# Attention queries rounded by GpSimd instead of ScalarE, and the first slab of the output projection taken by halves of the tokens

## The chip, the cores and the metric

The kernel runs on one core of a Trainium2 chip. A core has five engines that run their own instruction queues in order and meet only at semaphores: TensorE (PE, matrix products into PSUM), VectorE (DVE), ScalarE (ACT), GpSimd (POOL) and SyncE (SP, which issues DMAs). The metric is device time of one launch in microseconds (us); lower is better. The profile shows one execution.

## The reference

One inference step of a small two-layer network with 512 latent tokens and 128 context tokens of width 1024, all in float32. What matters here is the attention of each layer and the projection behind it:

```
def blocked_attention(q, k, v, sink=None):
    ...
    scale = HEAD_DIM ** -0.5
    def one_block(qi):
        s = jnp.einsum('bkgqd,bksd->bkgqs', qi, k, preferred_element_type=jnp.float32) * scale
        p = attn_probs(s, sink)
        return jnp.einsum('bkgqs,bksd->bkgqd', p.astype(v.dtype), v)
...
def even_mixer(h, w_in, conv_w, q_gain, k_gain, w_out, ctx_kv, rope):
    ...
    y = jnp.concatenate([ya, merge_heads(o)], axis=-1) @ w_out
```

There are 8 query heads and 2 key heads of 64 channels. Latent queries see 256 cached keys and the latent keys (all 512 in layer 0, a band of three blocks of 128 in layer 1, where a sink logit per head joins the softmax). Context queries see the context keys alone. Layer 1 has pooled channels where layer 0 has convolved ones; in both, attention output and the other 512 channels go through one output matrix of 1024 x 1024.

## The kernel before, in words

**Numbers as pairs.** TensorE multiplies rounded numbers (fp32r) fast, so each operand is kept as a rounded high part and a low part, the rest. A product of two such operands takes three matmuls (high by high, high by low, low by high). The high part is a cast; the low part is a subtraction.

**Attention by units.** Work is cut into ten units in each layer: units 0 to 7 are the eight heads for the 512 latent queries, units 8 and 9 the two key heads for the context. `units` (L459) runs the latent units for each engine: a loop of three turns with two units each, then units 6 and 7. For unit `u`, with `nu` the next one, the engines do this:

- ScalarE casts the unit's queries from `q` into `qA` (`q_hi`, L1369), two instructions of 64 x 512, one for each half of the partitions. `qA` has two buffers, used in turn by even and odd units. In the kernel before, the casts for `nu` stand in ScalarE's queue behind the first exponential of `u` (L1405).
- VectorE subtracts to get the low part `qB` (`q_lo`, L1820).
- TensorE multiplies queries with keys to find each query's greatest score (`max_scores`, L893, matmuls at L898), in four blocks. VectorE reduces each block (L1828) and keeps the four maxima (L1840 in layer 0, L1847 in layer 1).
- TensorE turns the maxima into a row (`turn_max`, L921) and ScalarE copies the row into `qB` (L1377), so that the scores come out with the maximum subtracted.
- TensorE computes the scores of six key tiles one after the other (`scores`, L934 and L937), ScalarE takes exponentials (`exps`, L1399), and TensorE multiplies with the values (`values`, L956; L953 is the sink). The four blocks of `max_scores` for `nu` are laid between key tiles 1 to 4 of `u`.
- ScalarE copies the result out of PSUM (L1420). VectorE normalises it (`out`, L1849: a reciprocal at L1853 and a product at L1855). GpSimd casts the result into `mix_hi` (L615) and subtracts to get `mix_lo` (L617).

**What sets the order.** All queues are written out by hand. VectorE's queue (L1863 to L1879) prepares units 0, 1 and 2 (low queries and maxima), then takes `out` of unit 0, the preparation of unit 3, `out` of unit 1, the preparation of unit 4 and so on; the semaphore `q_hi_done` tells it and TensorE that a unit's casts are finished. In unit 7 TensorE has the maxima of the context units instead (`max_context`, L905, matmuls at L911).

**Output projection.** Slab 0 of four (`slab` with `ready`, L725) takes the eight blocks of 128 input channels in the order 4 to 7, then 0 to 3, because channels 4 to 7 are not attention's. Before block 0 it waits for the attention output of the latent tokens (`out_kept`) and of the context tokens (`ctx_kept`). Each block has two output tiles, and each product is issued for tokens 0 to 319 and 320 to 639 in turn; the latter half holds the context tokens (512 to 639). A finished tile is added to the residual by VectorE (L1896), which frees the PSUM tile for the next slab.

Of the kernel before, what the change touches and what calls it, by code (L numbers as in the profile page):

```python
# [22 lines left out]
P = 128  # L23
# [5 lines left out]
HALF = TOK // 2  # L29
PAST = 256  # L30
HD = 64
# [26 lines left out]
UNITS = 10  # L58
# [88 lines left out]
def build(nc, xT_d, kept_d, mixer_d, route_d, iota_d, slots0_d, cond_d, condT_d, wsh_d, wmod_d, ws_d, y_d, newk_d, newv_d, rows_d, slots_d, gates_d):  # L147
    with ExitStack() as ctx:
# [273 lines left out]
        def unit_rows(u):  # L422

            g = u % 2
            return slice(g * HD, g * HD + HD), slice((1 - g) * HD, (1 - g) * HD + HD)
# [14 lines left out]
        def blocks(a):  # L440
            return a.rearrange("p (b n) -> p b n", b=4)

        def att_out(u):

            return tB(u % 2, 512)
# [13 lines left out]
        def units(eng, unit):  # L459

            with eng.Fori(0, 3) as i:
                unit(0, 1, i)
                unit(1, 2, i)
            unit(6, 7, 0)
            unit(7, None, 0)
# [88 lines left out]
        def _(pool):  # L554
# [30 lines left out]
            def attention(l):  # L585
                G = nc.gpsimd

                pool.wait_ge(tile_done, T_ATT[l])
                pool.wait_ge(mixer_in, 16)
                for g in range(2):  # L590
                    rows, others = unit_rows(g)
                    kc = mx("kc", l * PAST, PAST)[rows]
                    alone(G.tensor_copy(keysA[g][rows, 0:PAST], kc))
                    alone(G.tensor_tensor(keysA[g][others, 0:PAST], kc, keysA[g][rows, 0:PAST].bitcast(F32), ALU.subtract))
                    if g == 0:
                        if l == 1:
                            alone(G.tensor_copy(masks_r[:, 0], mx("mprev")))
                            alone(G.tensor_copy(masks_r[:, 1], mx("mnext")))
                        G.tensor_copy(ident_r[:], ident).then_inc(cached_ready, 1)
                    alone(G.tensor_copy(keysB[g][0:HD, 0:PAST], kc))  # L600
                    alone(G.memset(keysB[g][HD:HD + 1].bitcast(F32), -1.0))
                    alone(G.memset(vals[g][:, :, others], 1.0))
                    alone(G.tensor_copy(vals[g][:, 0:PAST // P, rows],
                                        mx("vc", l * PAST, PAST).rearrange("p (t n) -> p t n", n=P)[:, :, rows]))
                    alone(G.memset(den_row[HD:HD + 1, g, others], 1.0))

                    G.memset(den_row[HD:HD + 1, g, rows], 0.0).then_inc(out_kept, 1)
                    pool.wait_ge(out_kept, (CTX_UNITS + 2) * l + g + 1)
                pool.wait_ge(cached_ready, l + 1)

                def unit(u, nu, i):
                    n, out = UNITS * l + u + 1, blocks(att_out(u)[unit_rows(u)[0]])
                    pool.wait_ge(out_ready, i * 2 + n)
                    pool.wait_ge(out_kept, i * 2 + ((CTX_UNITS + 2) * l + u + 2))
                    G.tensor_copy(unit_mix(mix_hi, u, i), out).then_inc(out_hi_done, 1)  # L615
                    pool.wait_ge(out_hi_done, i * 2 + (CTX_UNITS * l + u + 1))
                    G.tensor_tensor(unit_mix(mix_lo, u, i), out, unit_mix(mix_hi, u, i).bitcast(F32), ALU.subtract  # L617
                                    ).then_inc(out_kept, 1)

                units(pool, unit)  # L620

            load_mods(1, 9)
# [83 lines left out]
        def _(pe):  # L706
# [16 lines left out]
            def slab(s, t, b_hi, b_lo, n=TOK, kk=KT, it=0, sstep=0, tstep=0, ready=None, order=range(KT), late=None, hook=None):  # L723

                if ready is not None:  # L725

                    outs = [tile_slot(t + c, it, tstep) for c in range(2)]
                    pe.wait_ge(w_lo_done, s + 1)
                    for n_k, kt in enumerate(order):
                        ready(kt)  # L730
                        for c in range(2):
                            w = (slice(None), kt, slice(c * P, c * P + P))
                            ins = three(outs[c], w_hi[s % 2][w], w_lo[s % 2][w], b_hi[:, kt], b_lo[:, kt], n_k == 0, n_k == kk - 1, n)
                            if n_k == kk - 1:
                                ins.then_inc(tile_done, 1)
                    return
                for c in range(2):
                    out = tile_slot(t + c, it, tstep)
                    if c == 0:
                        pe.wait_ge(w_hi_done, it * sstep + (s + 1))  # L740
                        pe.wait_ge(w_lo_done, it * sstep + (s + 1))
                    for kt in range(kk):
                        if late is not None and c == 0 and kt >= kk - 2:
                            pe.wait_ge(prod_lo, late - kk + kt + 1)
                        w = (slice(None), kt, slice(c * P, c * P + P))
                        ins = three(out, w_hi[s % 2][w], w_lo[s % 2][w], b_hi[:, kt], b_lo[:, kt], kt == 0, kt == kk - 1, n)
                        if kt == kk - 1:
                            ins.then_inc(tile_done, 1)
                        if hook is not None and kt in (kk // 2 - 1, kk - 1):
                            hook(c, int(kt == kk - 1))  # L750
# [247 lines left out]
            def project_out(l):  # L998
                if l == 0:
                    pe.wait_ge(prod_lo, P_FFN)  # L1000
                else:
                    pe.wait_ge(pm_free, M_NORM[3])

                def attended(kt):
                    if kt == 0:
                        pe.wait_ge(out_kept, (CTX_UNITS + 2) * (l + 1))
                        pe.wait_ge(ctx_kept, l + 1)


                slab(S_OUT[l], T_OUT[l], mix_hi, mix_lo, ready=attended, order=(4, 5, 6, 7, 0, 1, 2, 3))  # L1010
                for n in range(1, 4):
                    slab(S_OUT[l] + n, T_OUT[l] + 2 * n, mix_hi, mix_lo)

# [209 lines left out]
        def _(act):  # L1223
# [120 lines left out]
            def qk_norm(l):  # L1344
                act.wait_ge(tile_done, T_ATT[l])
                act.wait_ge(rotated, 5 * l + 3)

                def key_hi(g):

                    rows, _ = unit_rows(g)  # L1350
                    A(keysA[g][rows, PAST:KEYS], k[rows], ACT.Copy).then_inc(k_hi_done, 1)

                key_hi(0)
                q_hi(l, 0, 0)
                key_hi(1)
                for g in range(2):
                    last = A(keysB[g][0:HD, PAST:KEYS], k[unit_rows(g)[0]], ACT.Copy)
                last.then_inc(key_rows_in, 1)
                act.wait_ge(pm_done, M_V[l] + 1)
                for g in range(2):  # L1360
                    rows, _ = unit_rows(g)
                    last = A(vals[g][:, PAST // P:, rows], pm[:, 0:TOK].rearrange("p (t n) -> p t n", n=P)[:, :, rows], ACT.Copy)
                last.then_inc(pm_free, 1)

                act.dma_start(newk_d[l], k[:, LAT:TOK]).then_inc(kv_out, 16)
                taken(act, T_IN[l] + 2 * S_QKV[l] + 5)
                act.dma_start(newv_d[l], v[:, LAT:TOK]).then_inc(kv_out, 16)

            def q_hi(l, u, i):  # L1369
                for half_rows in (slice(0, HD), slice(HD, P)):  # L1370
                    A(blocks(q_top(u)[half_rows]), unit_q(u, i), ACT.Copy).then_inc(q_hi_done, 1)

            def attention(l):
# [28 lines left out]
                def unit(u, nu, i):  # L1402
                    for k in range(len(attn_tiles(l, u))):
                        exps(u, k, i)
                        if nu is not None and k == 0:  # L1405
                            q_hi(l, nu, i)
                        if nu is None and k in (0, 2):
                            q_hi(l, CTX_UNITS + k // 2, 0)
                        if nu is None and k == 4:
                            max_row(CTX_UNITS, 0)  # L1410
                    if nu is not None:
                        max_row(nu, i)
                    else:
                        sink_row(CTX_UNITS, 0)
                        max_row(CTX_UNITS + 1, 0)

                    last = key_step(l, u, len(attn_tiles(l, u)) - 1)
                    act.wait_ge(values_done, i * 12 + (last + 1))
                    act.wait_ge(out_kept, i * 2 + ((CTX_UNITS + 2) * l + u + 1))
                    A(att_out(u), po, ACT.Copy).then_inc(po_free, 1)  # L1420
# [930 lines left out]
```

## Time and profile before

| | |
|---|---|
| median of 3 runs | 1701.59 us (1700.77 to 1703.06) |
| the profiled execution | 1700.75 us, span 1699.0 us |
| granted TensorE clock, mean of the span | 0.962 of full speed |
| TensorE matmuls busy | 1598.0 us (94%) |
| VectorE busy | 1140.1 us (67%) |
| ScalarE busy | 676.5 us (40%) |
| GpSimd busy | 223.8 us (13%) |

A row of the timeline reads: start, duration, engine, line, operation, output <- inputs, count, and in brackets the engine's idle time before it with what ended it. A start counts from the beginning of the span. Matmuls are pipelined, so their ends are modelled. The chain of waits is followed back from the last instruction, and shows at each moment what the end of the program hung on.

### The profile page before, as it was taken

What the parts mean: (1) busy time and instruction counts of PE and PEld (TensorE: products, weight loads), DVE (VectorE), ACT (ScalarE), POOL (GpSimd) and SP (SyncE); (2) the same over time, 40 slices, a digit from 0 to 9 for tenths busy, and PEclk for the clock granted to TensorE, in tenths of its full rate; (3) what the DMA queues carried; (4) which work ended last, traced back from release to release, by engine and by line L of the source; (5) the groups of instructions that cost most, each with busy time, mean ns of one, the idle gap of its engine ahead of it and who ended that gap; (6) DMA issues with size and microseconds to landing.
All of it is one profiled execution on the core that took longest, in us unless ns stands there. A gap on an engine that the chain in (4) does not pass through costs nothing.

```text
span 1699.0 us, 27179 instructions
## 1 busy us (share of the span) xinstructions
PE 1598.0 (94%) x10297; PEld 1464.4 (86%) x10297; DVE 1140.1 (67%) x1637; ACT 676.5 (40%) x907; POOL 223.8 (13%) x246
## 2 busy tenths in 40 slices
PE   6999889989999999999989899988899999999996
PEld 2999744989999999999889665967899999999986
DVE  5877578875456566656766467435677777878885
ACT  3312355233211221122333445234565566565563
POOL 0000111320000000000400111213011011011020
PEclk9999899989999999999899799988999999999998
DMA  9443000324334444444221000115776676577594
GB/s 375 166 149 128 32 0 1 125 75 137 105 138 149 146 143 160 149 149 146 91 75 50 29 0 1 68 56 204 262 261 220 230 259 225 207 236 262 206 345 151
DMA packets 45150, 251.04 MB, mean 148 GB/s; under 512 B 5612, under 2 KB 6396, under 8 KB 23200
## 3 DMA queue, kind: packets, MB, share of 16 engines
q1 hardware_dynamic: 28160, 192.16, 31.3%
q0 software_dynamic: 16352, 57.76, 10.8%
q8 instruction: 42, 0.69, 0.2%
q10 hardware_dynamic: 576, 0.26, 0.1%
q14 instruction: 20, 0.16, 0.0%
HBM read 237.01 MB, written 13.22 MB: 147 GB/s over the span
## 4 chain that ended last, share of the span: by engine, by line
PE 80%; DVE 7%; issue 5%; ACT 4%; DMA 2%; POOL 1%; SPq 0%; ACTq 0%; DVEq 0%; POOLq 0%
PE pp L720 45%; PE pp L1167 8%; PE popr L956 4%; PE pp L1168 4%; PE pm L720 3%; PE pp L898 2%; PE popr L720 1%; PE pp L1088 1%; ACT w_hi L1487 1%; DVE w_lo L1942 1%; PE pp L1171 1%; DMA xT<-in_xT 1%; DMA raw<-in_ws 1%; PE pm L934 1%; DVE dump L1631 1%
## 5 line engine op out<-in xcount | busy, mean ns | idle before, releaser
L720 PE MATMUL pp<-h_hi,w_hi 128*128 128x320 f32 x1152 | 271.4, 317 | 11.7 <-DVE h_lo L1690 10.4
L720 PE MATMUL pp<-h_lo,w_hi 128*128 128x320 f32 x1152 | 265.5, 312 | 0.0
L720 PE MATMUL pp<-h_hi,w_lo 128*128 128x320 f32 x1152 | 264.9, 311 | 0.0
L1167 PE MATMUL pp<-g_hl,w_hi 128*128 128x384 f32 x784 | 233.0, 359 | 5.8 <-DVE tmpA L2140 3.6
L720 PEld LDWEIGHTS pp<-h_hi,w_hi 128*128 128x128 f32 x1152 | 195.6, 191 | 18.4 <-issue 16.1
L1942 DVE TENSOR_TENSOR w_lo<-raw,w_hi 128x2048 fp32r<-128x2048 f32 x81 | 185.2, 2287 | 36.4 <-ACT w_hi L1487 36.2
L1615 DVE TENSOR_TENSOR w_lo<-raw,w_hi 128x2048 fp32r<-128x2048 f32 x56 | 128.8, 2300 | 107.5 <-ACT w_hi L1231 107.5
L1168 PE MATMUL pp<-g_hl,w_lo 128*128 128x192 f32 x784 | 198.1, 253 | 0.0
L720 PEld LDWEIGHTS pp<-h_lo,w_hi 128*128 128x128 f32 x1152 | 195.9, 191 | 0.0
L720 PEld LDWEIGHTS pp<-h_hi,w_lo 128*128 128x128 f32 x1152 | 195.5, 190 | 0.0
L1231 ACT ACTIVATE w_hi<-raw 128x2048 fp32r<-128x2048 f32 x56 | 106.9, 1910 | 190.6 <-PE pp L720 190.6
L1631 DVE SCALAR_TENSOR_TENSOR dump<-modraw,scond 128x1024 f32<-128x1024 f32 x128 | 168.5, 1316 | 9.8 <-DVE dump L1631 4.5
L1487 ACT ACTIVATE w_hi<-raw 128x2048 fp32r<-128x2048 f32 x81 | 153.8, 1908 | 18.6 <-DMA raw<-in_ws 13.6
L1167 PEld LDWEIGHTS pp<-g_hl,w_hi 128*128 128x128 f32 x784 | 149.6, 191 | 6.2 <-DVE w_lo L1942 3.9
L1168 PEld LDWEIGHTS pp<-g_hl,w_lo 128*128 128x128 f32 x784 | 151.4, 193 | 0.0
L582 POOL DMA_DIRECT2D modraw<-in_wmod x78 | 41.6, 534 | 564.4 <-DVE dump L1631 448.8
L956 PE MATMUL popr<-probs,vals 128*128 128x512 f32 (+2 forms) x200 | 104.2, 605 | 5.7 <-ACT probs L1399 5.7
L1896 DVE SCALAR_TENSOR_TENSOR xT<-pp,modv,xT 128x320 f32<-128x320 f32 (+2 forms) x120 | 45.1, 432 | 72.5 <-PE pp L720 72.5
L1828 DVE TENSOR_REDUCE rowmax<-pp 128x1 f32<-128x768 f32 (+2 forms) x64 | 54.5, 856 | 45.1 <-PE pp L901 23.9
L1399 ACT ACTIVATE probs<-pm 128x512 f32<-128x512 f32 (+2 forms) x100 | 54.4, 546 | 71.6 <-PE pm L939 41.1
L1942 DVE TENSOR_TENSOR w_lo<-scond,w_hi 128x2048 fp32r<-128x2048 f32 x27 | 61.8, 2288 | 29.7 <-ACT w_hi L1487 29.7
L720 PE MATMUL pp<-fh_hi,w_hi 128*128 128x320 f32 x352 | 80.3, 309 | 0.1
(324 smaller groups left out, 3141.0 us busy)
## 6 DMA issues: line engine op xcount, KB each, us to landing
raw<-in_ws SPq DMA_DIRECT2D x137, 1024.0 KB, 4.9
modraw<-in_wmod POOLq DMA_DIRECT2D x80, 512.0 KB, 3.5
scond<-in_ws SPq DMA_DIRECT2D x27, 1024.0 KB, 4.9
mod_first<-in_wmod SPq DMA_DIRECT2D x4, 1024.0 KB, 15.9
out_y<-tok SPq DMA_DIRECT2D x7, 512.0 KB, 5.7
mod_first<-in_wsh SPq DMA_DIRECT2D x3, 1024.0 KB, 11.8
xT<-in_xT SPq DMA_DIRECT2D x2, 1280.0 KB, 18.7
token_rows<-tok SPq DMA_DIRECT2D x5, 512.0 KB, 3.0
```

The costliest lines, as they stand in the source:

```text
L720: ins = mm(out[:, at_bank(lo, hi)], x, y[:, lo:hi], start=f, stop=end)
L956: mm(out[:, at], vals[u % 2][:, t], probs[x % 3][:, at], start=k == 0 and l == 0, stop=k == len(tiles) - 1).then_inc(values_done, 1)
L1167: ins = mm(out, w_hi[c % 3][a], both, start=kt == 0, stop=False)
L1168: mm(out[:, 0:CAP], w_lo[c % 3][a], g_hl[:, kt, 0], start=False, stop=False)
L1231: A(w_hi[s % 2][:], raw[s % 2][:], ACT.Copy).then_inc(w_hi_done, 1)
L1399: A(probs[x % 3][:, b0 * P:b1 * P], pm[:, x % 2 * 512 + b0 * P:x % 2 * 512 + b1 * P], ACT.Exp, scale=SCALE).then_inc(exp_done, 1)
L1487: A(w_hi[c0 % 3][:], raw[c0 % 4][:], ACT.Copy).then_inc(w_hi_done, 1)
L1615: V.tensor_tensor(w_lo[s % 2][:], raw[s % 2][:], w_hi[s % 2][:].bitcast(F32), ALU.subtract).then_inc(w_lo_done, 1)
L1631: V.scalar_tensor_tensor((dump if prod is None else prod)[:], w, 1.0, scond[:, x], ALU.mult, ALU.mult, accum_out=modv[:, bass.ds(at + n, 1 ...
L1828: V.tensor_reduce(rowmax[:, u % 2, b:b + 1], pp[t % 2][:, 0:n], AX, ALU.max).then_inc(tile_free[t % 2], 1)
L1896: last = V.scalar_tensor_tensor(xT[:, d, a:b], pp[t % 2][:, at_bank(a, b)], modv[:, gate + d, x:x + 1], xT[:, d, a:b], ALU.mult, ALU.add)
L1942: V.tensor_tensor(w_lo[c0 % 3][:], raw[c0 % 4][:], w_hi[c0 % 3][:].bitcast(F32), ALU.subtract).then_inc(w_lo_done, 1)
```

## The change

ScalarE keeps the casts of units 0 and 1, both now before its attention loop. GpSimd takes those of units 2 to 9: in its step for unit `u` it waits until TensorE has finished the scores of `u` (so that `qA` is free), casts the queries of unit `u + 2`, and then goes on with the output of unit `u`. In the step of unit 6 it casts for units 8 and 9. Slab 0 of the output projection runs all eight blocks for tokens 0 to 319 first, then all eight for tokens 320 to 639; only the second pass waits for the context tokens.

```
@@ gpsimd, attention(l) @@
+                def split_queries(u, i):
+                    for half_rows in (slice(0, HD), slice(HD, P)):
+                        G.tensor_copy(blocks(q_top(u)[half_rows]), unit_q(u, i)).then_inc(q_hi_done, 1)
+
                 def unit(u, nu, i):
+                    if u < CTX_UNITS - 1:
+                        pool.wait_ge(scores_done, i * 12 + key_step(l, u, len(attn_tiles(l, u)) - 1) + 1)
+                        split_queries(u + 2, i)
+                    if u == CTX_UNITS - 2:
+                        split_queries(u + 3, i)
                     n, out = UNITS * l + u + 1, blocks(att_out(u)[unit_rows(u)[0]])
                     pool.wait_ge(out_ready, i * 2 + n)
...
+                pool.wait_ge(q_hi_done, 2 * (UNITS * l + 2))
                 units(pool, unit)
@@ tensor, project_out(l) @@
-                def attended(kt):
-                    if kt == 0:
-                        pe.wait_ge(out_kept, (CTX_UNITS + 2) * (l + 1))
-                        pe.wait_ge(ctx_kept, l + 1)
-                slab(S_OUT[l], T_OUT[l], mix_hi, mix_lo, ready=attended, order=(4, 5, 6, 7, 0, 1, 2, 3))
+                s, t = S_OUT[l], T_OUT[l]
+                outs = [tile_slot(t + c, 0, 0) for c in range(2)]
+                pe.wait_ge(w_lo_done, s + 1)
+                for h in range(2):
+                    at = slice(h * HALF, (h + 1) * HALF)
+                    for kt in (4, 5, 6, 7, 0, 1, 2, 3):
+                        if kt == 0:
+                            pe.wait_ge(out_kept, (CTX_UNITS + 2) * (l + 1))
+                            if h:
+                                pe.wait_ge(ctx_kept, l + 1)
+                        for c in range(2):
+                            w, out = (slice(None), kt, slice(c * P, c * P + P)), outs[c][:, at_bank(at.start, at.stop)]
+                            mm(out, w_hi[s % 2][w], mix_hi[:, kt, at], start=kt == 4, stop=False)
+                            mm(out, w_hi[s % 2][w], mix_lo[:, kt, at], start=False, stop=False)
+                            ins = mm(out, w_lo[s % 2][w], mix_hi[:, kt, at], start=False, stop=kt == 3)
+                            if h and kt == 3:
+                                ins.then_inc(tile_done, 1)
@@ scalar, qk_norm(l) @@
                 last.then_inc(pm_free, 1)
+                q_hi(l, 1, 0)
@@ scalar, attention(l), unit(u, nu, i) @@
                         exps(u, k, i)
-                        if nu is not None and k == 0:
-                            q_hi(l, nu, i)
-                        if nu is None and k in (0, 2):
-                            q_hi(l, CTX_UNITS + k // 2, 0)
```

GpSimd's queue before, in one turn of the attention loop of layer 0 (two units; `mix_hi` and `mix_lo` are the output's parts, `tmpB` the normalised output; register instructions carry the waits):

```order
L614 REGISTER_ALU [waits out_ready]
L615 ISA [waits out_kept]
L615 COPY mix_hi<-tmpB 64x512
L617 REGISTER_ALU [waits out_hi_done]
L617 TENSOR_TENSOR mix_lo<-tmpB,mix_hi 64x512
L614 REGISTER_ALU [waits out_ready]
L615 ISA [waits out_kept]
L615 COPY mix_hi<-tmpB 64x512
L617 REGISTER_ALU [waits out_hi_done]
L617 TENSOR_TENSOR mix_lo<-tmpB,mix_hi 64x512
```

The same turn now (`qA<-q` are the query casts):

```order
L614 ISA [waits scores_done]
L614 COPY qA<-q 64x512 x2
L623 ISA
L624 REGISTER_ALU [waits out_ready]
L625 ISA [waits out_kept]
L625 COPY mix_hi<-tmpB 64x512
L627 REGISTER_ALU [waits out_hi_done]
L627 TENSOR_TENSOR mix_lo<-tmpB,mix_hi 64x512
L618 REGISTER_ALU
L614 ISA [waits scores_done]
L614 COPY qA<-q 64x512 x2
```

The casts for the unit two ahead stand in front of the output of the unit itself and behind the output of the unit before it.

GpSimd's queue now, behind the loop of layer 0, for units 6 and 7 (`q_over_k` is the query buffer of unit 9):

```order
L614 CAST qA<-q 64x512 [waits scores_done]
L614 CAST qA<-q 64x512
L614 CAST q_over_k<-q 64x512 x2
L625 CAST mix_hi<-tmpB 64x512 [waits out_kept,out_ready]
L627 TENSOR_TENSOR mix_lo<-tmpB,mix_hi 64x512 [waits out_hi_done]
L625 CAST mix_hi<-tmpB 64x512 [waits out_kept,out_ready]
L627 TENSOR_TENSOR mix_lo<-tmpB,mix_hi 64x512 [waits out_hi_done]
```

Here four casts came in front of the outputs of units 6 and 7, which stood alone before.

## Rows read from the trace of the kernel before

**Rows 1.** The page, part 1: busy time of each engine, share, instructions.

```profile
PE 1598.0 (94%) x10297; PEld 1464.4 (86%) x10297; DVE 1140.1 (67%) x1637; ACT 676.5 (40%) x907; POOL 223.8 (13%) x246
```

**Rows 2.** Busy time by stretch (length, engines, granted clock, DMA): both attention stages.

```profile
200.40:297.30 96.90, 89.08 (x300) 49.01 (x301) 68.50 (x65) 54.45 (x90) 14.19 (x14) 0.96 0.00 0
958.00:1066.00 108.00, 102.09 (x452) 65.61 (x453) 65.06 (x75) 54.69 (x103) 16.14 (x16) 0.90 0.00 0
```

**Rows 3.** Timeline, layer 0, unit 1: start, duration, instruction, idle before.

```profile
214.16 1.28 ACT L1371 ACTIVATE qA<-q 64x512 fp32r x2
...
215.57 0.61 PE L898 MATMUL pp<-keysA,qA 128*128 128x512 f32 x2 [0.26 <-ACT qA L1371]
```

**Rows 4.** Timeline, layer 0, from unit 1 to unit 2.

```profile
222.33 0.17 DVE L1840 CAST rowmax_r<-rowmax 128x4 fp32r<-128x4 f32 x1
...
225.92 0.68 DVE L1855 TENSOR_TENSOR tmpB<-tmpB,spread 64x512 f32<-64x512 f32 x1
...
226.45 1.13 PE L956 MATMUL popr<-probs,vals 128*128 128x512 f32 x2 [1.65 <-ACT probs L1399]
226.86 0.61 POOL L615 CAST mix_hi<-tmpB 64x512 f32 x1 [28.38 <-DVE tmpB L1855]
227.64 1.28 POOL L617 TENSOR_TENSOR mix_lo<-tmpB,mix_hi 64x512 f32 x1 [0.17 <-POOL mix_hi L615]
...
227.83 0.61 PE L898 MATMUL pp<-keysA,qA 128*128 128x512 f32 x2 [0.25 <-ACT qA L1371]
```

**Rows 5.** Line L615, GpSimd's casts: ns min/median/max, first and last start, shapes.

```profile
L615 POOL CAST mix_hi<-tmpB x16: 603/610/1083, 226.9 to 1064.5; 64x512 f32 x12, 64x512 fp32r<-64x512 f32 x4
```

**Rows 6.** Timeline, layer 0, later units: maxima matmuls and kept maxima.

```profile
234.56 0.17 DVE L1840 CAST rowmax_r<-rowmax 128x4 fp32r<-128x4 f32 x1
...
250.98 1.26 PE L898 MATMUL pp<-keysA,qA 128*128 128x512 f32 x2
...
258.82 0.17 DVE L1840 CAST rowmax_r<-rowmax 128x4 fp32r<-128x4 f32 x1
...
280.51 0.17 DVE L1840 CAST rowmax_r<-rowmax 128x4 fp32r<-128x4 f32 x1
```

**Rows 7.** Timeline, layer 1: the same two instructions.

```profile
983.37 0.16 DVE L1847 TENSOR_TENSOR rowmax_r<-rowmax,sink 128x4 fp32r<-128x4 f32 x1
...
999.57 0.67 PE L898 MATMUL pp<-keysA,qA 128*128 128x256 f32 x3
...
1006.67 0.16 DVE L1847 TENSOR_TENSOR rowmax_r<-rowmax,sink 128x4 fp32r<-128x4 f32 x1
...
1024.49 1.12 PE L898 MATMUL pp<-keysA,qA 128*128 128x256 f32 x3
...
1033.23 0.16 DVE L1847 TENSOR_TENSOR rowmax_r<-rowmax,sink 128x4 fp32r<-128x4 f32 x1
...
1044.65 0.16 DVE L1847 TENSOR_TENSOR rowmax_r<-rowmax,sink 128x4 fp32r<-128x4 f32 x1
```

**Rows 8.** Busy time by stretch, around a stop of TensorE in layer 0.

```profile
247.90:249.60 1.70, 0.02 (x2) 0.01 (x1) 1.67 (x2) 1.66 (x3) 0.00 (x0) 1.00 0.00 0
249.60:253.00 3.40, 3.40 (x7) 2.03 (x8) 2.32 (x3) 1.82 (x3) 1.87 (x2) 0.51 0.00 0
```

**Rows 9.** Timeline, ScalarE in layer 0 ahead of the loop.

```profile
199.87 0.58 ACT L1377 ACTIVATE qB<-popr 1x512 fp32r<-1x512 f32 x1 [2.74 <-PE popr L921]
```

**Rows 10.** Timeline, unit 7 of both layers: context maxima, their turning.

```profile
290.97 0.41 PE L921 MATMUL popr<-ident_r,rowmax_r 128*1 128x128 f32 x4 [0.65 <-DVE rowmax_r L1840]
...
1049.43 1.74 PE L911 MATMUL pp<-keysA,qA 128*128 128x128 f32 x4
...
1055.26 0.40 PE L921 MATMUL popr<-ident_r,rowmax_r 128*1 128x128 f32 x4
```

**Rows 11.** The chain of waits in layer 1: first slab (start, us, what).

```profile
1066.99 14.14 PE pp L720 x90
1081.15 1.15 DVE xT L1896 x3
```

**Rows 12.** Timeline, layer 0: TensorE's start on the next slab.

```profile
314.59 0.90 PE L720 MATMUL pp<-mix_hi,w_hi 128*128 128x320 f32 x2 [2.17 <-DVE xT L1896]
```

## The prediction

> **What bounds the kernel now.** I read the page's shares first [rows 1]: TensorE is busy 94% of the span, GpSimd 13%, so GpSimd looks free for more work. Shares are means over stages, so I went on to the two attention stages, by the timeline and the chain of waits. In each, eight units of one head follow each other, and the stretches hold 96.9 us in layer 0 and 108.0 us in layer 1 [rows 2]; the rounded queries are read nowhere behind them.
>
> Inside a unit I looked for what ScalarE's rounding holds up. In unit 1 of layer 0 ScalarE casts twice from 214.16 to 215.44, and TensorE, whose maxima matmuls of the next unit (L898) need both, idles 0.26 us for them [rows 3]. That idle time is what the change can take away per unit there.
>
> Then I looked at what GpSimd does and when. The rows in which layer 0 passes from unit 1 to unit 2 show it [rows 4]. VectorE keeps the maxima of unit 2 at 222.33 (call that instant M), then normalises unit 0 by a reciprocal and a product that ends at 226.60 (225.92 + 0.68). Only that lets GpSimd start on unit 0's output: a cast at 226.86 and a difference that ends at 228.92, which is 6.59 after M. In the kernel before, TensorE starts the maxima of unit 3 at 227.83, 5.50 after M, and needs nothing from GpSimd for it.
>
> **The change part by part.**
>
> *Queries on GpSimd.* Its queue is strictly in order, and the rows of the order show what stands there now: for unit u the wait on the scores and the two casts for unit u+2, then the wait for u's normalised output, cast and difference. So the casts for unit 3 (asked for in the step of unit 1) stand behind the output of unit 0. They are two units ahead in the program; on the clock they come after VectorE's normalisation, which itself comes after the maxima of unit 2. TensorE wants them in unit 2, behind its second score and first value product. That closes a ring: maxima of u kept, normalise u-2, GpSimd's output of u-2, casts for u+1, maxima of u+1. The wait on the scores is long past then and costs nothing.
>
> The ring's length from rows: M to the end of the output, 6.59 [rows 4]. Two casts: GpSimd's cast of this 64x512 shape takes 0.61 at the median, 0.60 to 1.08 [rows 5]; VectorE stands still in the ring at that moment, so I take 0.61 twice, with 0.17 for the start, the gap between GpSimd's cast and difference in [rows 4]: 7.98. From a finished cast to the matmul 0.13 (215.44 to 215.57, [rows 3]). So M to the next maxima is 8.1.
>
> From those maxima to the next M: 227.83 to 234.56, 6.73 at full clock [rows 4, 6]. The new period is 14.8 us at full clock. Before, M of unit 2 to M of unit 7, five periods, was 222.33 to 280.51 = 58.2 in layer 0 [rows 4, 6] and 983.37 to 1044.65 = 61.3 in layer 1 [rows 7]. Five new ones take 74.15 in each: +16.0 and +12.9. The casts for units 0 to 2 are early (ScalarE's, and GpSimd's behind no output), so the ring starts at M of unit 2. The 1.28 us table load of ScalarE at each turn of the loop, part of the old periods, hides in the new wait.
>
> *TensorE's clock.* At 227.58 (227.83 less 0.25 of idle time) TensorE has done what it may do before the next maxima, 5.25 after M, with 1.65 us of idle time in front [rows 4]; in the ring it stands 2.85 us more, about 4.5 us in a unit. Before, it was all but idle for the 1.70 us from 247.90, and the granted clock of the 3.40 us from 249.60 was 0.51, the lower level of 1.2 GHz [rows 8]. The piece from maxima to M then took 7.84 (250.98 to 258.82) instead of 6.73, 1.11 more [rows 6]; in layer 1 a piece took 8.74 (1024.49 to 1033.23) where another took 7.10 (999.57 to 1006.67), 1.64 more [rows 7]. With a longer stop in each unit I take 1.4, between the two, in all ten: +14.0. The Trainium skill ("TensorE: Matmul & The Clock Gate", Part 1, HAM oscillation) says that a stop between bursts of matmuls can throttle the engine again each time round the loop; the row at 249.60 agrees, yet the 1.65 us at 226.45 went without it. By that rule the price is due in every unit, and the sum is the 1749 below; without any fall it is 1735.
>
> *Gain of ScalarE's casts gone.* Unit 1 of layer 0 alone still has it: -0.3. In layer 1 I count nothing. The cast pair for unit 1 moves ahead of the loop, into ScalarE's 2.74 us of idle time before 199.87, 1.28 us against 2.74 [rows 9]; without that cover it would cost at most 1.28 per layer.
>
> *The tail.* The casts for the two context units follow the same ring: 8.1 after M of unit 7. TensorE then has three steps of scores and values and the second context's maxima to do before it turns the first one's maxima: 1049.43 to 1055.26 took 5.83 with a 1.28 pair of ScalarE's casts inside [rows 10], so between 4.55 and 5.83; I take 5.0. Then 13.1 after M against 10.46 (280.51 to 290.97) and 10.61 (1044.65 to 1055.26) [rows 6, 7, 10]: +2.6 and +2.5.
>
> *First slab by halves.* The same 96 matmuls with 96 weight loads, in another order; 24 more of them stand in front of the wait for the context tokens. In layer 1 the slab ran without that wait: 90 matmuls in 14.14 us, 0.157 each, and then VectorE's add of the first tile stands on the chain [rows 11]. The first tile is now complete 3 matmuls before the end instead of 6, so that add starts 0.5 us later, and the next slab waits for it: +0.5. In layer 0 TensorE waits 2.17 us for VectorE there [rows 12], whose queue holds weights and modulation products in front, so neither the halves nor the later tile count. Gain bound: less than 1 us; loss bound: 1 us for both layers.
>
> Sum: 16.0 + 12.9 + 14.0 - 0.3 + 5.1 + 0.5 = +48.2 us. The profiled execution took 1700.75 us around a span of 1699.0, and the median of the three runs is 1701.59; after both stages everything only shifts, since no stage behind them waits on a clock of its own. 1700.75 + 48.2 = 1749; against the median it is the same within 1 us.
>
> **Rivals.**
> *The same ring at full clock.* The stop does not bring TensorE to its lower level. For: ScalarE's table load held TensorE up 1.65 us at 226.45 with no fall (that unit's piece is the 6.73) [rows 4]. Against: the new stop is more than twice that. +34.2 with no 14.0, 1735.
> *The ring with slow casts.* GpSimd's cast took up to 1.08 [rows 5]. For: several do when VectorE subtracts at the same time. Against: in the ring VectorE waits. Three casts, 0.47 more each, ten times: +14, 1763.
> *No ring: the casts come in time.* If GpSimd held the casts for u+1 ready within 4.0 us of M, TensorE would never wait, and the 0.26 would go in some seven units of layer 0, with ScalarE's next exponential earlier: -2 to -4, 1698, not slower than before. For: GpSimd idles 28 us before 226.86 [rows 4], so it has room. Against: that idle time ends with VectorE's product, 4.27 after M, and the casts stand behind what follows it; 4.0 is passed before GpSimd has even begun. It decides only if the queue let the casts pass.
> *Two units ahead in name only* is my forecast, so the rival that the change does not do what it says has no case of its own.
>
> **How the numbers follow.** The ring with falls of the clock: 0.65, 1749 (its own range 1741 to 1757: price per unit between 1.1 and 1.64, tail 0.5 to either side, and 3 for spans on GpSimd, which are rough). Full clock: 0.18, 1735. Slow casts or a low level that lasts longer than any row shows: 0.12, 1763 and more. No ring: 0.03. Nothing measurable: 0.02. 0.2% is 3.4 us, about what a measurement can tell here. Faster 0.03, same 0.02, slower 0.95. The range runs from the full clock's 1733 to 1764.
>
> **What would show it.** Right: in each stage L898 begins about 8 us after VectorE kept the maxima, from unit 3 on, and what ends TensorE's idle time there is GpSimd's cast of qA; VectorE's low part of the queries waits for the same; the distance between kept maxima is 15 to 16.5 us from unit 2 to 7; GpSimd's casts for unit u+1 begin right after its difference for u-2; a granted clock near 0.8 in the stages instead of 0.96 and 0.90 [rows 2]; the first slab's stretch unchanged within 1 us. Wrong: casts that begin at the end of the scores, before the output of the unit in front, or a period under 13 us. The clock's part is wrong if the stages grow as forecast with pieces of 6.7.

## The result, and the profile after

The changed kernel takes 1765.68 us (median of 4 runs, 1763.77 to 1769.86) against 1702.32 us for the kernel before in the same comparison: a ratio of 1.0375, interval 1.0357 to 1.0393. That is 63 us slower. The forecast was 1749 with a range up to 1764, so the direction was right and the time lies 1.7 us beyond the range. The profiled execution took 1763.77 us around a span of 1762.0 us. Line numbers moved by 10 to 18: L898 is now L909, L615 and L617 are L625 and L627, L1840 and L1847 are L1858 and L1865, L1855 is L1873, L720 is L731. Each experiment's kernel has its own line numbers.

The busy times of the page, part 1, after:

```profile
PE 1628.0 (92%) x10297; PEld 1482.6 (84%) x10297; DVE 1136.4 (64%) x1637; ACT 654.7 (37%) x875; POOL 242.5 (14%) x278
```

Against [rows 1] GpSimd has 18.7 us more in 32 more instructions, ScalarE 21.8 us less in as many fewer. TensorE has the same 10297 matmuls but 30.0 us more of busy time: the same products ran more slowly. That is the first sign of its clock. Busy time by stretch (length, then busy time and count of PE, PEld, DVE, ACT, POOL, then the granted clock, DMA share and rate) for the two attention stages; a clock of 1.00 is TensorE's upper level of 2.4 GHz, 0.50 the lower one of 1.2 GHz, and what lies between is a mean over time at either:

```profile
199.60:328.70 129.10, 100.38 (x299) 56.64 (x300) 65.89 (x65) 42.27 (x72) 23.54 (x30) 0.81 0.00 0
985.90:1130.40 144.50, 125.51 (x452) 81.11 (x453) 63.40 (x75) 43.17 (x86) 23.81 (x31) 0.71 0.00 0
```

In [rows 2] these stages held 96.9 and 108.0 us at clocks of 0.96 and 0.90. They are 32.2 and 36.5 us longer, which is all of the loss and some more. The timeline of one unit in layer 0 answers to [rows 4], from the kept maxima of unit 2 to those of unit 3 (start, duration, instruction, and in brackets the idle time before it with what ended it):

```profile
222.43 0.17 DVE L1858 CAST rowmax_r<-rowmax 128x4 fp32r<-128x4 f32 x1
...
226.03 0.68 DVE L1873 TENSOR_TENSOR tmpB<-tmpB,spread 64x512 f32<-64x512 f32 x1
...
226.97 0.61 POOL L625 CAST mix_hi<-tmpB 64x512 f32 x1 [14.11 <-DVE tmpB L1873]
227.75 1.25 POOL L627 TENSOR_TENSOR mix_lo<-tmpB,mix_hi 64x512 f32 x1 [0.17 <-POOL mix_hi L625]
229.06 1.28 POOL L614 CAST qA<-q 64x512 fp32r x2
...
230.47 0.79 PE L909 MATMUL pp<-keysA,qA 128*128 128x512 f32 x1 [2.77 <-POOL qA L614]
...
239.23 0.17 DVE L1858 CAST rowmax_r<-rowmax 128x4 fp32r<-128x4 f32 x1
```

Read it downwards and it is the ring: maxima kept at 222.43, unit 0 normalised by 226.71, its output by 229.00, only then the casts for unit 3, by 230.34, and the maxima matmul at 230.47, whose 2.77 us of idle time the cast ended. That is 8.04 us after the kept maxima. The kept maxima come 16.80 us apart here; the first and the last of the ring in each layer:

```profile
222.43 0.17 DVE L1858 CAST rowmax_r<-rowmax 128x4 fp32r<-128x4 f32 x1
...
307.35 0.17 DVE L1858 CAST rowmax_r<-rowmax 128x4 fp32r<-128x4 f32 x1
...
1012.32 0.15 DVE L1865 TENSOR_TENSOR rowmax_r<-rowmax,sink 128x4 fp32r<-128x4 f32 x1
...
1106.55 0.16 DVE L1865 TENSOR_TENSOR rowmax_r<-rowmax,sink 128x4 fp32r<-128x4 f32 x1
```

Five periods take 84.92 us in layer 0 and 94.23 in layer 1, where [rows 4, 6, 7] have 58.18 and 61.28: 26.7 and 33.0 us more. Behind them the next slab starts here:

```profile
346.11 0.56 PE L731 MATMUL pp<-mix_hi,w_hi 128*128 128x320 f32 x2 [2.29 <-DVE xT L1914]
```

That is 38.76 us after the last kept maxima of layer 0 instead of 34.08 [rows 6, 12]. The chain of waits has the same start in layer 1 (start, us, what), in the changed kernel:

```profile
1146.83 42.52 PE pp L731 x288
```

and in the kernel before:

```profile
1082.34 42.52 PE pp L720 x288
```

There it comes 40.28 us after the last kept maxima instead of 37.69 [rows 7].

Last, the clock in the same kernel: the piece from maxima matmul to kept maxima, once in each layer:

```profile
230.47:239.23 8.76, 8.76 (x24) 5.42 (x24) 4.52 (x6) 2.38 (x4) 0.00 (x0) 0.75 0.00 0
1020.33:1032.55 12.22, 12.22 (x41) 10.20 (x42) 3.85 (x7) 1.75 (x4) 0.00 (x0) 0.50 0.00 0
```

TensorE is busy in all of both pieces. In layer 0 the mean of 0.75 means a low clock for half of the piece, in layer 1 it is low for the whole of it. The forecast allowed 8.13 for the first (6.73 + 1.4) and nothing as long as the second.

### The profile page after: what moved, and what is told of

It is laid out like the page before. It is cut to its first block, busy times and chain, and to the rows that moved or that the text cites. A ratio compares the mean times of both kernels' runs of the same rounds, so it can differ in the third digit from the quotient of the medians.

```text
span 1762.0 us, 27191 instructions
## 1 busy us (share of the span) xinstructions
PE 1628.0 (92%) x10297; PEld 1482.6 (84%) x10297; DVE 1136.4 (64%) x1637; ACT 654.7 (37%) x875; POOL 242.5 (14%) x278
## 4 chain that ended last, share of the span: by engine, by line
PE 77%; DVE 9%; issue 5%; ACT 3%; POOL 2%; DMA 2%; SPq 1%; POOLq 0%; DVEq 0%; ACTq 0%
PE pp L731 43%; PE pp L1188 7%; PE popr L967 4%; PE pp L1189 3%; PE pm L731 3%; DVE spread L1871 2%; PE pp L909 2%; PE popr L731 1%; PE pp L1109 1%; DMA mod_first<-in_wsh 1%; PE pp L1192 1%; ACT w_hi L1505 1%; PE pm L945 1%; DVE w_lo L1960 1%; DVE dump L1649 1%
## 5 line engine op out<-in xcount | busy, mean ns | idle before, releaser
L731 PE MATMUL pp<-h_hi,w_hi 128*128 128x320 f32 x1152 | 270.9, 317 | 11.6 <-DVE h_lo L1708 10.4
L731 PE MATMUL pp<-h_hi,w_lo 128*128 128x320 f32 x1152 | 264.8, 311 | 0.0
L731 PE MATMUL pp<-h_lo,w_hi 128*128 128x320 f32 x1152 | 264.8, 311 | 0.0
L731 PEld LDWEIGHTS pp<-h_hi,w_hi 128*128 128x128 f32 x1152 | 195.1, 191 | 17.9 <-issue 16.1
L731 PEld LDWEIGHTS pp<-h_lo,w_hi 128*128 128x128 f32 x1152 | 195.0, 190 | 0.0
L731 PEld LDWEIGHTS pp<-h_hi,w_lo 128*128 128x128 f32 x1152 | 194.6, 190 | 0.0
L967 PE MATMUL popr<-probs,vals 128*128 128x512 f32 (+2 forms) x200 | 121.3, 696 | 6.1 <-ACT probs L1421 6.1
L909 PE MATMUL pp<-keysA,qA 128*128 128x128 f32 (+2 forms) x176 | 72.7, 510 | 34.5 <-POOL qA L614 28.7
L909 PEld LDWEIGHTS pp<-keysA,qA 128*128 128x128 f32 x176 | 42.5, 268 | 72.8 <-issue 61.7
## 6 DMA issues: line engine op xcount, KB each, us to landing
xT<-in_xT SPq DMA_DIRECT2D x2, 1280.0 KB, 18.7
```

The source lines that it names most:

```text
L731: ins = mm(out[:, at_bank(lo, hi)], x, y[:, lo:hi], start=f, stop=end)
L909: last = mm(out[:, at:at + n], q_top(u)[:, b * P:(b + 1) * P], keysA[u % 2][:, k0:k0 + n], start=True, stop=mask is None)
L967: mm(out[:, at], vals[u % 2][:, t], probs[x % 3][:, at], start=k == 0 and l == 0, stop=k == len(tiles) - 1).then_inc(values_done, 1)
```

## The experiments

The theory after the result: the ring of units sets the period (maxima to maxima through VectorE, GpSimd's output and its casts), and what came on top of the forecast is TensorE's lower clock, brought about by the ring's stop. The rivals: the halves of the slab, the slower casts as such, or something in the stages that is not TensorE's clock.

### e1_halves: the halves alone

The kernel before, with the first slab by halves and ScalarE's casts as they were.

```
-  slab(S_OUT[l], T_OUT[l], mix_hi, mix_lo, ready=attended, order=(4, 5, 6, 7, 0, 1, 2, 3))
+  for h in range(2):
+      at = slice(h * HALF, (h + 1) * HALF)
+      for kt in (4, 5, 6, 7, 0, 1, 2, 3):
...
```

> The kernel before with only the first slab of the output projection taken by halves; ScalarE still rounds the queries one unit ahead. Theory (the ring through GpSimd makes the whole difference): within 1 us of the kernel before, about 1702 to 1703. Rival (the halves have a part in the longer tails, which grew by 4.7 us in layer 0 and 2.6 us in layer 1): 1705 to 1709.

The `...` stands for the rest of the slab as the change has it. Measured 1700.88 us (12 runs), ratio 1.0002, interval 0.9985 to 1.0019. The halves are worth nothing either way, within 3 us.

### e2_gpsimd: GpSimd's casts alone

The changed kernel with the first slab put back into its old order: e1's edit, undone.

> The changed kernel with the first slab undone; GpSimd rounds the queries. Theory: as slow as the changed kernel, 1763 to 1769. Rival (the halves cost part of it): 1759 to 1762.

Measured 1767.5 us (4 runs), ratio 1.0415, interval 1.0381 to 1.045. All of the loss comes with the casts.

### e3_casts_first: the same casts, ahead of the output in the queue

GpSimd's queue in short, in words instead of code:

```
-  unit(u): wait scores(u);  casts(u + 2);  wait normalised(u);  output(u)
+  wait scores(0);  casts(2)
+  unit(u): wait scores(u + 1);  casts(u + 3);  wait normalised(u);  output(u)
```

> GpSimd keeps the casts, but in its queue the casts for unit u+2 stand in front of the output of unit u-1 instead of behind it; nothing else differs from the changed kernel. Theory (the ring closes only because of that order): the casts end within 3 us of the last scores of u, TensorE waits for none of them, kept maxima again 10.9 to 13.3 us apart, 1697 to 1702. Rival (casts on GpSimd are themselves slow or disturb VectorE): still 10 us or more above the kernel before.

Measured 1694.8 us (12 runs), ratio 0.9976, interval 0.9961 to 0.9992: the whole loss is gone, and the kernel is a little faster than the one before. The same engine does the same casts; only their place in its queue differs. GpSimd's timeline in layer 0 of this kernel:

```profile
222.18 1.28 POOL L614 CAST qA<-q 64x512 fp32r x2 [9.16 <-PE pm L957]
227.18 0.93 POOL L624 CAST mix_hi<-tmpB 64x512 f32 x1 [3.72 <-DVE tmpB L1882]
228.27 1.27 POOL L626 TENSOR_TENSOR mix_lo<-tmpB,mix_hi 64x512 f32 x1 [0.17 <-POOL mix_hi L624]
235.56 1.27 POOL L614 CAST qA<-q 64x512 fp32r x2 [6.01 <-PE pm L957]
```

The casts for unit 3 now begin at 222.18, released by TensorE's scores (pm) and not by VectorE, 0.42 us before the maxima of unit 2 are kept (222.60); in the changed kernel they began 6.63 us after. The kept maxima of units 5 and 7:

```profile
259.81 0.18 DVE L1867 CAST rowmax_r<-rowmax 128x4 fp32r<-128x4 f32 x1
...
280.60 0.17 DVE L1867 CAST rowmax_r<-rowmax 128x4 fp32r<-128x4 f32 x1
```

They stand 20.79 us apart, against 21.69 in [rows 6]: some 0.45 us a unit is what ScalarE's casts cost in layer 0, a little more than the 0.26 of [rows 3]. Over all five periods this execution, the slowest of its twelve (1701.63 us), shows almost nothing of it, 58.00 us against 58.18; the same queue in e8's profiled execution (1693.27 us) takes 54.79. First e3, then e8:

```profile
222.60:280.60 58.00, 53.58 (x181) 30.66 (x180) 43.34 (x41) 25.53 (x42) 17.41 (x21) 0.94 0.00 1
```

```profile
222.39:277.18 54.79, 50.39 (x181) 29.03 (x180) 43.35 (x41) 25.52 (x43) 17.41 (x21) 1.00 0.00 1
```

The two kernels differ only in the slab behind this stage, the other engines' busy times are equal, and the clock is 0.94 or 1.00: the lower clock takes a share without the ring too, and not the same one each time.

### e4_fill: TensorE kept busy in one of its two waits

```
 if b == 0:
+    for _ in range(fill[0]):      # 14 for units 3 to 7, else none
+        mm(out[:, 0:512], keysA[u % 2][:, 0:P], keysA[u % 2][:, 0:512], start=True, stop=True)
     pe.wait_ge(q_hi_done, i * 4 + 2 * (UNITS * l + u + 1))
```

> The changed kernel, in which TensorE, before it waits for the casts of units 3 to 7, runs 14 more matmuls of 128 x 512 into the PSUM tile that the maxima overwrite next (some 3 us at full clock; their results are not used). Theory (the ring's stop drops TensorE's clock, and that price is about 31 us, not the 14 forecast): the granted clock stays near 1, kept maxima 14.8 to 15.5 us apart, 1736 to 1745. Rival (the ring is longer for another reason than the clock): 1763 or more.

Measured 1743.48 us (4 runs), ratio 1.0255, interval 1.0225 to 1.0285. TensorE does more work, and the kernel is some 20 us faster than without it (22 by the medians, 1.2% by the ratios): at least so much of the loss was the clock. It lies inside the 1736 to 1745 of the theory. TensorE's timeline in two units of layer 0:

```profile
227.07 1.25 PE L971 MATMUL popr<-probs,vals 128*128 128x512 f32 x2 [1.68 <-ACT probs L1432]
227.63 5.37 PE L910 MATMUL pp<-keysA 128*128 128x512 f32 x14
232.84 0.51 PE L913 MATMUL pp<-keysA,qA 128*128 128x512 f32 x2
...
242.83 3.78 PE L910 MATMUL pp<-keysA 128*128 128x512 f32 x14
247.44 0.62 PE L913 MATMUL pp<-keysA,qA 128*128 128x512 f32 x2 [0.83 <-POOL qA L614]
```

In the second unit the filling ends in time, the cast releases the maxima, and the period is 14.71 us (239.48 to 254.19), where the forecast's ring at full clock has 14.8. In the first, ScalarE's wait of 1.68 us stands ahead of it; the fourteen matmuls then take 5.37 us instead of 3.78 and overrun the casts. So the theory's time held, but not all of its signs: the clock was 0.96 over the five periods of each layer instead of near 1, and the periods took 14.7 to 16.6 us instead of 14.8 to 15.5. The experiment is blunt there, and e9 mends that.

### e5_longer_casts: each cast made longer

```
-  G.tensor_copy(blocks(q_top(u)[half_rows]), unit_q(u, i))
+  ones = ...      # a column of ones, broadcast to the shape
+  G.tensor_tensor(blocks(q_top(u)[half_rows]), unit_q(u, i), ones, ALU.mult)
```

> The changed kernel with GpSimd's query casts made longer: a product with ones, two inputs, in place of a copy (the same rounded queries). The two-input operation of this shape took 1.25 us in the ring of the changed kernel, the copy 0.61, so a pair is about 1.28 longer. Theory (the ring of units sets the period): every period from unit 2 to 7 and the tail grow by 1.28 in each layer, 12 x 1.28 = +15.4, and the longer stop of TensorE may lengthen the stretches at its lower clock by up to 10 more: 1781 to 1791 against the changed kernel's 1766. Kept maxima 18 us apart in layer 0, 18 to 21.5 in layer 1. Rival (GpSimd's casts are last by chance only; TensorE's low clock sets the period by itself): 1766 to 1770.

Measured 1779.82 us (4 runs), ratio 1.0481, interval 1.0466 to 1.0496: 14.1 us over the changed kernel by the medians, 18 by the ratios. The rival's 1766 to 1770 is out. My own 1781 was missed by a microsecond, because the product with a broadcast one is shorter than I took it to be; a pair in GpSimd's timeline:

```profile
229.59 2.15 POOL L615 TENSOR_TENSOR qA<-q,vals 64x512 fp32r<-64x512 f32 x2
```

2.15 against 1.28 is 0.87 a unit. What GpSimd does longer, the ring passes on: the ten periods of this profiled execution are 8.6 us longer than those of the changed kernel, and ten times 0.87 is 8.7, though not evenly (3.4 in layer 0, 5.2 in layer 1). The kept maxima lie 17.1 to 18.9 us apart in layer 0 and 18.0 to 21.1 in layer 1. The tails are 1.1 and 5.0 us longer, with two pairs of casts in each (3.5 us in all); why layer 1's grew by more is not shown.

### e6_ring_in_0 and e7_ring_in_1: the ring in one layer

The queue in short again:

```
+  if l == 0:      # e7: l == 1
       unit(u): wait scores(u); casts(u + 2); wait normalised(u); output(u)
+  else:
+      the order of e3
```

> GpSimd's queue as in the changed kernel in layer 0 only; in layer 1 the casts for two units ahead stand in front of the output of the unit before (the order that took the ring away). From the ledger of the changed kernel, layer 0's stage with its tail cost 31.5 us, and 3.6 of them were gone at the start of layer 1. Theory (each layer pays for its own ring, its clock included): some 1697 + 28 to 31, 1724 to 1730. Rival (the low clock in layer 1's long pieces is carried over from layer 0's ring, so part of layer 0's price falls due in layer 1): over 1732.

> The ring in layer 1 only; layer 0 in the order without it. From the ledger of the changed kernel, layer 1's stage with its tail cost 36.6 us, less 1.5 behind it. Theory (each layer pays for its own ring): 1697 + 34 to 37, 1730 to 1735, with whole pieces of some 12 us from maxima to kept maxima at a granted clock of 0.50 in three of five units again. Rival (those pieces come from what the ring of layer 0 left behind): layer 1 pays as layer 0 did, 27 to 31: 1723 to 1728, and pieces of 8 to 9 us.

e6 took 1730.12 us (4 runs), ratio 1.0186, interval 1.0171 to 1.0201. That is the upper end of the theory's 1724 to 1730, and under the rival's 1732. e7 took 1723.14 us (5 runs, 1721.36 to 1738.46), ratio 1.0138, interval 1.0123 to 1.0153. The theory's 1730 to 1735 failed and the rival's time came out. But one execution of e7 took 1738.46, and it was the profiled one; the others took 1721 to 1724. The kept maxima of its layer 1, units 2, 3 and 7:

```profile
980.49 0.16 DVE L1893 TENSOR_TENSOR rowmax_r<-rowmax,sink 128x4 fp32r<-128x4 f32 x1
1000.72 0.16 DVE L1893 TENSOR_TENSOR rowmax_r<-rowmax,sink 128x4 fp32r<-128x4 f32 x1
...
1081.68 0.16 DVE L1893 TENSOR_TENSOR rowmax_r<-rowmax,sink 128x4 fp32r<-128x4 f32 x1
```

All five periods are 20 us long, so this execution is not like the others; e10 shows another. As to the rival's reason, that layer 0's ring leaves the long pieces behind: they are all here, with no ring in layer 0. And in e6, behind a ring in layer 0, layer 1 without one took 61.35 us from unit 2 to unit 7 (1014.26 to 1075.61), the 61.28 of [rows 7]: nothing is carried into a stage that has no ring.

### e10_ring_in_1_again

> The kernel with the ring in layer 1 only once more, for its profile: its executions took 1722 four times and 1738 once, and the profiled one was that of 1738, with all five pieces of layer 1 at a clock of 0.50. Theory (the number of whole pieces at the lower level differs from execution to execution, at some 3.5 us a piece): 1721 to 1724 with at most one such piece, or 1738 with five; the ring's 8.0 us from kept maxima to the next maxima the same in either. Rival (the 16 us lie elsewhere): five whole pieces at 0.50 again at a time near 1722.

This execution took 1725.72 us. Layer 1's kept maxima of units 2 and 3, and the last:

```profile
980.71 0.16 DVE L1893 TENSOR_TENSOR rowmax_r<-rowmax,sink 128x4 fp32r<-128x4 f32 x1
...
997.36 0.16 DVE L1893 TENSOR_TENSOR rowmax_r<-rowmax,sink 128x4 fp32r<-128x4 f32 x1
...
1064.97 0.16 DVE L1893 TENSOR_TENSOR rowmax_r<-rowmax,sink 128x4 fp32r<-128x4 f32 x1
```

Five periods take 84.26 us here and 101.19 in the other execution. Their first period by halves, from kept maxima to maxima matmul and from there to the next kept maxima; first this execution, then the one of 1738:

```profile
980.71:988.72 8.01, 4.54 (x16) 1.75 (x15) 4.18 (x4) 2.88 (x5) 3.08 (x4) 0.79 0.00 0
988.72:997.36 8.64, 8.61 (x42) 6.64 (x42) 3.86 (x7) 1.75 (x4) 0.00 (x0) 0.80 0.00 0
```

```profile
980.49:988.50 8.01, 4.37 (x15) 1.75 (x15) 4.19 (x4) 2.88 (x5) 3.08 (x4) 0.94 0.00 0
988.50:1000.72 12.22, 12.22 (x41) 10.20 (x42) 3.85 (x6) 1.75 (x4) 0.00 (x0) 0.50 0.00 0
```

The ring's first half is 8.01 us in both. The second half is 8.64 or 12.22 us, at a clock of 0.80 or 0.50, with TensorE busy throughout. So the same program pays 3.6 us more a unit or not, by how long the clock stays low. The clock also fell earlier in this execution, with a mean of 0.79 in the first half against 0.94. The theory that the number of such pieces differs from execution to execution stands; its figure of 1721 to 1724 was missed by 2 us. The five periods differ by 16.9 us and the whole times by 12.7; the other 4 us lie elsewhere in the kernel and were not followed.

### e8_first_old_slab: e3 without the halves

> GpSimd's casts in front of the output in its queue, as in the run that was faster than the kernel before, with the first slab of the output projection in its old order. Theory (the halves are worth nothing): 1694 to 1699, the same as with the halves within 2 us, and 0.1 to 0.4% under the kernel before. Rival (the small gain came from the halves, which only pay when the casts are early): 1699 to 1702, the same as the kernel before.

Measured 1696.7 us (12 runs), ratio 0.9985, interval 0.9972 to 0.9999. It lies in the theory's 1694 to 1699: the gain comes without the halves, as e1 said. It is small, and the interval ends just short of 1.

### e9_fill_both: TensorE kept busy in both waits

```
 scores(u, k, i)
+if k == 1: keep_busy(nu, 7, i)      # 7 spare 128x512 matmuls, units 2 to 7
 if k: values(u, k - 1, i)
+if k == 1: keep_busy(nu, 10, i)
```

> The changed kernel, in which TensorE runs spare matmuls (128x512, into the tile that the next maxima overwrite) in both of its waits from unit 2 to unit 7: seven in front of the first value product and ten behind it, in unit 7 too, 3.7 us at full clock together, so that they should end before the casts, some 8 us after the kept maxima. Theory (the whole price of the clock is TensorE's lower level after its waits; the rest is the ring and its tail at full clock, +34.2): 1730 to 1737, kept maxima 14.7 to 15.1 us apart in all ten periods, granted clock above 0.9 in both stages. Rival (part of what exceeded the ring at full clock is not TensorE's clock): 1743 and more, as with one filled wait, with periods of 16 us although the clock is up.

Measured 1731.68 us (4 runs) against 1698.24 us, ratio 1.0208, interval 1.0183 to 1.0233. Five periods of each layer by stretch, in this kernel:

```profile
223.12:297.34 74.22, 70.47 (x266) 44.77 (x265) 43.22 (x40) 25.55 (x43) 15.59 (x20) 1.00 0.00 1
998.13:1073.30 75.17, 74.14 (x366) 52.78 (x365) 39.91 (x47) 23.16 (x45) 15.54 (x20) 1.00 0.00 1
```

And the same five periods of the changed kernel:

```profile
222.43:307.35 84.92, 62.25 (x181) 35.16 (x180) 43.60 (x41) 25.52 (x43) 15.40 (x20) 0.80 0.00 0
1012.32:1106.55 94.23, 81.29 (x281) 54.10 (x280) 40.15 (x47) 23.12 (x45) 15.40 (x20) 0.66 0.00 0
```

The time lies in the theory's 1730 to 1737, and the ten periods take 14.7 to 15.3 us each. This settles it. VectorE, ScalarE and GpSimd have the same busy time in both kernels (43.2 and 43.6, 25.6 and 25.5, 15.6 and 15.4 us in layer 0), so nothing of theirs slowed down. TensorE has 85 more matmuls in each stretch, its clock is 1.00 instead of 0.80 and 0.66, and the stretches are 10.70 and 19.06 us shorter. Five periods of 14.8, the forecast's ring at full clock, are 74.15: measured 74.22 and 75.17. The rival (something besides TensorE's clock) is out.

## Why the prediction came out as it did

The sum against the two profiled spans, 1762.0 less 1699.0 = +63.0:

| term | forecast | measured | from |
|---|---|---|---|
| ring at full clock, ten periods | +28.9 | +29.9 | e9's 74.22 and 75.17 less 58.18 and 61.28 |
| TensorE's clock, ten periods | +14.0 | +29.8 | the changed kernel's periods less e9's: 10.70 and 19.06 |
| tails and first slabs | +5.6 | +7.3 | last kept maxima to next slab: +4.7 and +2.6 |
| ScalarE's casts, all else | -0.3 | -4.0 | between the layers -2.6, behind layer 1 -1.5, ahead +0.1 |

*The ring* held at every step: casts right behind the difference for u-2, 8.04 us to the maxima where 8.1 was forecast, the waits ended by qA, a cast pair of 1.28 with no sign of contention. The rival of slow casts named 1763 for them or for a longer low level; it was the latter. The kept maxima, forecast 15 to 16.5 us apart, were 16.8 to 17.2 apart in layer 0 and 16.6 to 20.6 in layer 1. e3 shows that the queue's order alone made it, and e9 that its length without the clock was right to 1 us. That 1 us lies in layer 1, where the sum took layer 0's 6.73 for a piece that [rows 7] already showed at 7.10.

*The step that failed* is the clock: "With a longer stop in each unit I take 1.4, between the two, in all ten: +14.0." Measured, the ten units cost 29.8: some 2.1 each in layer 0 and 3.8 in layer 1. The mechanism was right and the size was not. My bounds were 1.11, from a piece after a stop of 1.7 us [rows 6, 8], and 1.64, from one piece of layer 1 [rows 7]. I carried them over to a stop of some 4.5 us as if the clock stayed low as long as before. After this stop the first layer's pieces ran at some 0.75 and took 8.76 to 8.96 us, and three of the second's five ran at 0.50 for all of their 12 us, 5.1 us more than the 7.10 of [rows 7]. The other two took 8.57 and 8.70, within my bounds. Had all five been so, the time would have been some 11 us less, 1755 (an estimate from these pieces) and inside the range; but layer 0's pieces, 2.0 to 2.2 us over the 6.73, lie beyond the bound by themselves. The upper bound should have been a whole piece at the lower level: one busy throughout would take up to twice as long, 14.2 for 7.10 (an estimate from the two levels; 12.22 was reached), and [rows 2] already had layer 1 at 0.90 where layer 0 had 0.96.

The Trainium skill ("TensorE: Matmul & The Clock Gate", Part 1, "What's actually happening") says of the slow start of a kernel's matmuls that it varies from run to run and that, for modelling, it is under 1% of a typical kernel's span. Variation from run to run shows here too, though in the middle of the kernel: e7 and e10 are 12.7 us apart with one program. The figure does not carry over to a stop that comes back in every unit: here ten units cost 29.8 us, 1.7% of the span.

*The tail* of layer 0 was 4.7 instead of 2.6 us. The context's maxima began 7.95 us after the last kept maxima as forecast, but the three steps of scores and values behind them ran at the lower clock too, a mean of 0.71 from 315.30 to 323.62. With the waits filled (e9) the next slabs start here:

```profile
333.90 0.56 PE L731 MATMUL pp<-mix_hi,w_hi 128*128 128x320 f32 x2 [2.28 <-DVE xT L1932]
```

```profile
1111.65 42.52 PE pp L731 x288
```

That is 36.56 and 38.35 us after the last kept maxima, 2.5 and 0.7 us over the kernel before. So of the 7.3 us of the tails some 4.1 are the clock's too, which puts its whole price near 34 us.

*ScalarE's casts*, now gone, were worth more than I counted, some 0.45 a unit in layer 0 (e3), but the ring hid it.

*The halves* were forecast at +0.5. In layer 0 the slab's first matmul to the next slab's is 17.29 us before and after (297.30 to 314.59 in [rows 2, 12], 328.82 to 346.11 now), and e1 gives no difference.

The 4.0 us that came back behind the stages were not forecast ("after both stages everything only shifts"). They are no more than executions of one kernel differ by: 23 of the kernel before, beside e1, took 1692.7 to 1707.0 us. Where they come from was not followed further. Two bounds of the forecast were loose: 1733 is called the full clock's, whose own sum is 1735, and the terms named for 1741 to 1757 make 1742 to 1755. Nothing hangs on either.

## What to carry to other kernels

Work moved to an idle engine takes its place in that engine's in-order queue: before pricing it, follow what stands in front of it and ask whether that waits for a result of the step that the work is to feed. A ring found that way can be priced to a microsecond from the rows of its links; its clock price could not be read from shorter stops, and a safe upper bound is every matmul of the unit at half the clock, the lower of the two levels seen here. Placing the moved work ahead of the late wait (e3) cost nothing and turned a loss of 63 us into a gain of 4 (interval 1 to 7).

## What the runs showed that was not expected

The ring's waits cost some 34 us (e9 against the kernel before: 33 by the medians, 35 by the ratios), and the lower clock behind them nearly as much again: 17 spare matmuls a unit in those waits took some 30 us off the changed kernel (34 by the medians, 1.7% by the ratios), with no useful work added.

One program has two lengths of the same piece in layer 1, 8.64 or 12.22 us, with equal waits ahead of it and TensorE busy throughout (e7 and e10): none, three (the changed kernel) or all five units in an execution stayed at a clock of 0.50. With the ring in both layers the four executions took 1764 to 1770. The two rings alone add up to 1757 by the medians (1730 and 1723 are 33 and 26 us over e8's 1697), or to 1772 with e7's execution of 1738.

The clock ahead of a piece does not decide it. Two units of layer 1 in the changed kernel, each from kept maxima to maxima matmul and from there to the next kept maxima:

```profile
1032.55:1040.57 8.02, 6.00 (x17) 2.14 (x15) 4.20 (x4) 2.88 (x5) 3.08 (x4) 0.71 0.00 1
1040.57:1052.76 12.19, 12.19 (x41) 10.19 (x42) 3.84 (x6) 1.75 (x4) 0.00 (x0) 0.50 0.00 0
...
1073.32:1081.34 8.02, 6.07 (x17) 2.21 (x15) 4.20 (x4) 2.88 (x5) 3.08 (x4) 0.71 0.00 0
1081.34:1089.91 8.57, 8.56 (x42) 6.59 (x42) 3.84 (x6) 1.75 (x4) 0.00 (x0) 0.80 0.00 0
```

Both first halves take 8.02 us at 0.71, with TensorE busy for 6.0 and 6.1 of them; the piece behind takes 12.19 us in one and 8.57 in the other. What decides whether the clock comes back within such a piece is open.
